# Three weight fills of the first expert pair in one-time buffers, other places for the bias and combination products, and an inversion in two PSUM banks

### What does this kernel compute?

```python
wy = lax.linalg.triangular_solve(eye + lower, jnp.broadcast_to(eye, lower.shape),
                                 left_side=True, lower=True, unit_diagonal=True)
...
def expert(acc, ew):
    w1, b1, w2, b2, g_col = ew
    hh = xt @ w1 + b1                       # w1: 1024 x 2048
    glu = jnp.minimum(hh[:, 0::2], SWIGLU_LIMIT)
    lin = jnp.clip(hh[:, 1::2], -SWIGLU_LIMIT, SWIGLU_LIMIT)
    y = ((lin + 1.0) * (glu * jax.nn.sigmoid(SWIGLU_ALPHA * glu))) @ w2 + b2   # w2: 1024 x 1024
    return acc + g_col[:, None].astype(y.dtype) * y, None

out, _ = lax.scan(expert, jnp.zeros_like(xt), (w_e1, b_e1, w_e2, b_e2, gate_w.T))
```

### What was edited?

The first pair's last three fills (21, 22 and 23) go to three one-time places outside the ring: the first 2048 columns of xnT, a stretch of the cross attention's output weights, and a stretch of the output weights' old room. They are asked for after the last projection (made 5) and after the last router product (logits 3). All later fills shift in the ring by three places. The first pair is written out ahead of the loop on every engine. The next pair's hidden bias products move from after the output products to ahead of the turning of the activation, and the next pair's second hidden block (k = 1) moves ahead of the combination products. The final gain's load goes to another place and waits for one thing more. In the inversion, all products share banks 0 and 1 (two sides of each); banks 2 and 3 take every second key turn of the first STEP_SCAN steps, which are the steps between the inversion's levels.

```diff
+    def key_banks(k, p):
+        return (5, 6) if p == 0 or k >= STEP_SCAN else (2, 3)
...
+            even, odd = key_banks(k, p)
+            moved = n if k >= STEP_SCAN else n - 1
             lat, krc = lat_slots[b % NSLOT], kr_slots[b % NSLOT]
-            if n > 0:
-                pe.wait_ge(sa["even_moved"], n)
+            if moved > 0:
+                pe.wait_ge(sa["even_moved"], moved)
             for j in range(2):
-                pe.transpose(ps[:, 5, j * P:(j + 1) * P], lat[:, tile, j * P:(j + 1) * P], ident)
-
-            pe.transpose(ps[:, 5, 2 * P:3 * P], krc[:, tile:tile + 2, :].rearrange("p i n -> p (i n)"), ident).then_inc(sa["even_turned"], 1)
-            if n > 0:
-                pe.wait_ge(sa["odd_moved"], n)
+                pe.transpose(ps[:, even, j * P:(j + 1) * P], lat[:, tile, j * P:(j + 1) * P], ident)
+
+            pe.transpose(ps[:, even, 2 * P:3 * P], krc[:, tile:tile + 2, :].rearrange("p i n -> p (i n)"), ident).then_inc(sa["even_turned"], 1)
+            if moved > 0:
+                pe.wait_ge(sa["odd_moved"], moved)
             for j in range(2):
-                last = pe.transpose(ps[:, 6, j * P:(j + 1) * P], lat[:, tile + 1, j * P:(j + 1) * P], ident)
+                last = pe.transpose(ps[:, odd, j * P:(j + 1) * P], lat[:, tile + 1, j * P:(j + 1) * P], ident)
...
-            of_heads = lambda bank: ps[:, bank, 0:H * CHUNK].rearrange("p (h n) -> p h n", h=H)
+            of_heads = lambda bank, side: ps[:, bank, side * H * CHUNK:(side + 1) * H * CHUNK].rearrange("p (h n) -> p h n", h=H)
             for t in range(2):
                 dve_chain.link(dve, level_part(dve, 1, t))
                 dve.wait_ge(x_turned, t + 1)
-                nc.vector.tensor_copy(Xc[:, t], of_heads(2 + t)).then_inc(x_ready, 1)
+                nc.vector.tensor_copy(Xc[:, t], of_heads(t, 1)).then_inc(x_ready, 1)
...
-            def block_of(bank, h, half):
-                return ps[half, bank, h * CHUNK:(h + 1) * CHUNK]
+            def block_of(bank, side, h, half):
+                place = (side * H + h) * CHUNK
+                return ps[half, bank, place:place + CHUNK]
 
             for t in range(2):
                 for h in range(H):
                     for half in HALVES:
-                        last = pe.matmul(block_of(2 + t, h, half), XTc[half, t, h, :], ident[half, half], start=True, stop=True)
+                        last = pe.matmul(block_of(t, 1, h, half), XTc[half, t, h, :], ident[half, half], start=True, stop=True)
...
+            pe.wait_ge(sa["even_moved"], 2 * STEP_SCAN)
+            pe.wait_ge(sa["odd_moved"], 2 * STEP_SCAN)
...
     left_1 = late_moe.take([P, D])
+    xe = late_moe.take([P, KD, P])
     glu = late_moe.take([P, D])
     lin = late_moe.take([P, D])
     sg = late_moe.take([P, D])
     aT = late_moe.take([P, KD, P])
+    AT_YE = late_moe.at
     ye = late_moe.take([P, D])
-    xe = late_moe.take([P, KD, P])
+    assert AT_YE + 2048 <= AT_WXO + KD * D
+    SPARE = 3
+    FIRST_SPARE = FILLS - SPARE
+    spare = (xnT[:, :, :].rearrange("p k n -> p (k n)")[:, 0:2048], arena[:, AT_YE:AT_YE + 2048], arena[:, AT_WOUT + 2048:AT_WOUT + 4096])
+    spare_full = [sem(f"spare{i}_full") for i in range(SPARE)]
+    spare_used = sem("spare_used")
...
-    nf = Arena(arena, AT_WOUT + 2048).take([P, D])
+    nf = Arena(arena, AT_LEFT_0).take([P, D])
...
+    def slot_of(n):
+        return (n - SPARE) % RING
+
+    def uses(it, n):
+        return it * 2 + (n // RING + (0 if n % RING < SPARE else 1))
+
+    def wait_weights(pe, it, n):
+        if type(it) is int and it == 0:
+            if n < FIRST_SPARE:
+                pe.wait_ge(full[n % RING], (n // RING + 1) * 16)
+                return ring[n % RING]
+            pe.wait_ge(spare_full[n - FIRST_SPARE], 16)
+            return spare[n - FIRST_SPARE]
+        pe.wait_ge(full[slot_of(n)], uses(it, n) * 16)
+        return ring[slot_of(n)]
+
+    def used_up(it, n):
+        if type(it) is int and it == 0:
+            return free[n % RING] if n < FIRST_SPARE else spare_used
+        return free[slot_of(n)]
...
             sp.wait_ge(mo["bias_ready"], 1)
             for n in (1, 2):
-                fill(sp, n, 0)
+                fill_first(sp, n)
+            sp.wait_ge(mo["made"], 5)
+            for i in range(2):
+                fill(sp, FIRST_SPARE + i, 0, spare[i], spare_full[i])
+            sp.wait_ge(mo["logits"], 3)
+            fill(sp, FIRST_SPARE + 2, 0, spare[2], spare_full[2])
 
             sp.wait_ge(mo["rounds"], 1)
+            sp.wait_ge(mo["parts_ready"], NT + 1)
             sp.dma_start(nf, norm_final.partition_broadcast(P)).then_inc(fn["gain"], 16)
             nr = n_rounds(sp)
-            with sp.Fori(0, nr * PAIRS - 1) as it:
+            for n in range(RING, FIRST_SPARE):
+                sp.wait_ge(free[n % RING], 1)
+                fill_first(sp, n)
+
+            def fill_later(it, n, e):
+                sp.wait_ge(free[slot_of(n)], uses(it, n) - 1)
+                fill(sp, n, e, ring[slot_of(n)], full[slot_of(n)])
+
+            for n in range(RING):
+                fill_later(1, n, 2)
+            with sp.Fori(1, nr * PAIRS - 1) as it:
                 e = sp.snap((it % PAIRS) * 2)
                 after = sp.snap(((it + 1) % PAIRS) * 2)
                 for n in range(RING, FILLS):
-                    sp.wait_ge(free[n % RING], it * 2 + 1)
-                    fill(sp, n, e)
+                    fill_later(it, n, e)
                 for n in range(RING):
-                    sp.wait_ge(free[n % RING], it * 2 + 2)
-                    fill(sp, n, after)
+                    fill_later(it + 1, n, after)
             final = last_pair(sp)
             for n in range(RING, FILLS):
-                sp.wait_ge(free[n % RING], final * 2 + 1)
-                fill(sp, n, NE - 2)
+                fill_later(final, n, NE - 2)
...
             def start_hidden(it):
 
-                expert_bias(it, 0, range(4))
                 pe.wait_ge(lp["xe_ready"], it + 1)
                 hidden(it, 0)
+                hidden(it, 1)
...
-            def output(it):
+            def output(it, after):
+                pe.wait_ge(lp["clipped"], it + 1)
+                expert_bias(after, 0, range(4))
                 pe.wait_ge(lp["act"], it + 1)
...
+            expert_bias(0, 0, range(4))
             start_hidden(0)
-            nr = n_rounds(pe)
-            with pe.Fori(0, nr * PAIRS - 1) as it:
-                hidden(it, 1)
+
+            def pair(it, after):
+                hidden(it, 2)
                 turn_gates(it)
-                for k in range(2, KD):
+                for k in range(3, KD):
                     hidden(it, k)
-                after = pe.snap(it + 1)
-
                 pe.wait_ge(lp["added"], it * ADDS + ADDS)
                 gather(after)
                 pe.wait_ge(lp["xe_ready"], it + 2)
-                output(it)
+                output(it, after)
                 start_hidden(after)
                 combine(it)
+
+            nr = n_rounds(pe)
+            pair(0, 1)
+            with pe.Fori(1, nr * PAIRS - 1) as it:
+                pair(it, pe.snap(it + 1))
```

More of the change, by code:

```diff
@@ L1089, in sampled_dve @@
                 dve.wait_ge(sa["scored"], k - 1)
-            nc.vector.tensor_copy(KT[:, k % 2, p, 3 * P:5 * P], ps[:, 6, 0:2 * P]).then_inc(sa["odd_moved"], 1)
+            nc.vector.tensor_copy(KT[:, k % 2, p, 3 * P:5 * P], ps[:, key_banks(k, p)[1], 0:2 * P]).then_inc(sa["odd_moved"], 1)
         if b > 0 and m == 1:
@@ L1101, in even @@
                 act.wait_ge(sa["scored"], k - 1)
-            nc.scalar.copy(KT[:, k % 2, p, 0:3 * P], ps[:, 5, 0:3 * P]).then_inc(sa["even_moved"], 1)
+            nc.scalar.copy(KT[:, k % 2, p, 0:3 * P], ps[:, key_banks(k, p)[0], 0:3 * P]).then_inc(sa["even_moved"], 1)
         if b < DEC:
@@ L1170, in _ @@
                     if m + 1 < LEVELS:
-                        nc.vector.tensor_tensor(Xc[:, t], Xc[:, t], of_heads(t), ALU.subtract)
-                    nc.vector.tensor_tensor(XTc[:, t], XTc[:, t], of_heads(2 + t), ALU.subtract).then_inc(x_ready, 1)
+                        nc.vector.tensor_tensor(Xc[:, t], Xc[:, t], of_heads(t, 0), ALU.subtract)
+                    nc.vector.tensor_tensor(XTc[:, t], XTc[:, t], of_heads(t, 1), ALU.subtract).then_inc(x_ready, 1)
                 for k in level_steps(m, True):
@@ L1226, in _ @@
                         for half in HALVES:
-                            last = pe.matmul(block_of(t, h, half), CTc[half, t, h, :], Xc[half, t, h, :], start=True, stop=True)
+                            last = pe.matmul(block_of(t, 0, h, half), CTc[half, t, h, :], Xc[half, t, h, :], start=True, stop=True)
                     last.then_inc(y_made, 1)
@@ L1235, in _ @@
                             if m + 1 < LEVELS:
-                                pe.matmul(block_of(t, h, half), XTc[half, t, h, :], Yc[half, t, h, :], start=True, stop=True)
```

(70 more changed lines are left out.)

### What did one profiled run look like?

One profiled execution on the slowest core, in us unless ns is written; L12 is line 12 of the kernel. 1 busy time (PEld: TensorE's weight loads), 2 busy tenths in 40 slices (PEclk: granted clock), 3 DMA queues, 4 the chain that ended last, 5 costly groups with the idle time before them and its releaser, 6 DMA issues.

```text
span 1497.2 us, 21274 instructions
## 1 busy us (share of the span) xinstructions
PE 1385.4 (93%) x8579; PEld 685.2 (46%) x8579; DVE 460.6 (31%) x1116; ACT 238.2 (16%) x428; POOL 42.5 (3%) x37
## 2 busy tenths in 40 slices
PE   8999899899998989999998989989989899899896
PEld 7667776554486453333333333333333333333332
DVE  1856643553024252122122112211221131122213
ACT  1053322321012440000000000100000001011002
POOL 0000111000000320000000000000000000000000
PEclk9999999999999999999999999999999999999999
DMA  9111534438365649999999999999999999999996
GB/s 366 39 37 74 198 143 148 184 151 328 141 253 172 237 191 422 425 426 424 427 424 424 427 425 425 427 424 426 426 423 428 424 424 427 424 426 426 424 427 244
DMA packets 96724, 490.69 MB, mean 328 GB/s; under 512 B 9307, under 2 KB 14527, under 8 KB 61626
## 3 DMA queue, kind: packets, MB, share of 16 engines
q1 hardware_dynamic: 94074, 468.89, 76.4%
q0 software_dynamic: 2304, 20.97, 3.6%
q10 hardware_dynamic: 296, 0.11, 0.0%
HBM read 484.01 MB, written 6.04 MB: 327 GB/s over the span
## 4 chain that ended last, share of the span: by engine, by line
PE 41%; DMA 17%; DVE 6%; issue 2%; SPq 1%; ACT 1%; POOL 1%; DVEq 0%
DMA arena<-in_w_e 16%; PE ps L1985 15%; PE ps L2021 15%; PE ps L2033 4%; PE ps L1975 2%; PE ps L2008 2%; DVE arena L2545 1%; DVE arena L2555 1%; DVE arena L2552 1%; DVE arena L2553 1%; PE ps L2049 1%; PE ps L2063 1%; SPq L1459 1%; DMA arena<-in_cache_mem_k 1%; PE ps L2037 1%
## 5 line engine op out<-in xcount | busy, mean ns | idle before, releaser
L1985 PE MATMUL ps<-arena 128*64 128x512 f32 x2048 | 454.5, 595 | 18.0 <-DMA arena<-in_w_e 17.4
L1985 PEld LDWEIGHTS ps<-arena 128*64 128x64 f32 x2048 | 145.3, 137 | 299.2 <-issue 297.7
L2021 PE MATMUL ps<-arena 128*64 128x512 f32 x960 | 226.1, 631 | 2.1 <-ACT arena L2233 2.1
L2021 PEld LDWEIGHTS ps<-arena 128*64 128x64 f32 x960 | 78.4, 147 | 147.8 <-issue 134.9
L2552 DVE TENSOR_SCALAR arena<-ps 128x1024 f32<-128x1024 f32 x15 | 18.4, 1224 | 292.3 <-PE ps L1985 292.3
L2564 DVE COPY arena<-ps 128x512 f32<-128x512 f32 x15 | 10.4, 691 | 228.5 <-PE ps L2021 228.5
L2231 ACT ACTIVATE arena<-arena 128x1024 f32<-128x1024 f32 x15 | 15.9, 1058 | 324.3 <-DVE arena L2552 324.3
L2570 DVE TENSOR_TENSOR res<-res,ps 128x512 f32<-128x512 f32 x60 | 41.2, 687 | 81.1 <-PE ps L2033 81.1
L2008 PE MATMUL ps<-cst,arena 128*128 128x128 f32 x120 | 22.8, 352 | 43.7 <-DVE arena L2545 43.7
L1968 PEld LDWEIGHTS ps<-arena 128*128 128x128 bf16 x768 | 49.4, 99 | 14.2 <-issue 12.2
L1742 PE MATMUL ps<-arena 128*128 128x512 f32 x128 | 55.8, 594 | 0.0
(11 more groups left out here) (552 smaller groups left out, 1532.7 us busy)
## 6 DMA issues: line engine op xcount, KB each, us to landing
arena<-in_w_e SPq DMA_DIRECT2D x384, 1024.0 KB, 17.8
arena<-in_w_in SPq DMA_DIRECT2D x8, 1380.0 KB, 17.8
arena<-in_cache_mem_k SPq DMA_DIRECT2D x8, 1024.0 KB, 8.7
arena<-in_w_out SPq DMA_DIRECT2D x2, 2048.0 KB
arena<-in_w_xk SPq DMA_DIRECT2D x1, 4096.0 KB, 16.2
arena<-in_w_xv SPq DMA_DIRECT2D x1, 4096.0 KB, 13.7
arena<-in_w_xq SPq DMA_DIRECT2D x1, 4096.0 KB, 23.0
arena<-in_cache_mem_v SPq DMA_DIRECT2D x1, 4096.0 KB, 16.2
```

Source lines behind the costliest of these rows:

```text
L1985: last = pe.matmul(ps[64 * x:64 * x + 64, c, :], xe[:, k, 64 * x:64 * x + 64], ring[n % RING][:, c * 512:(c + 1) * 512], start=False, stop ...
L2021: last = pe.matmul(ps[64 * x:64 * x + 64, 4 + c, :], aT[:, k, 64 * x:64 * x + 64], ring[(n + x) % RING][:, j * D + c * 512:j * D + (c + 1) ...
```

### How fast was the old version?

| what | value |
| --- | --- |
| time, median of 3 runs | 1498.06 us (1497.56 to 1500.62) |
| the profiled execution's own time, and its span | 1499.03 us, 1497.2 us |
| busy share: TensorE, VectorE, ScalarE, GpSimd | 93%, 31%, 16%, 3% |
| expert weight fills | 384 of 1024 KB, 17.8 us from issue to landing (median) |
| read from HBM | 484.01 MB, 327 GB/s over the span |
| DMA in the 40 slices of the span | 9 tenths and 422 to 428 GB/s in slices 16 to 39, 244 GB/s in the last |

### Faster or slower?

About level: a run takes 0.3% less time than it did.

The changed kernel takes 1494.7 us (median of 20 runs, 1490.96 to 1500.36) against 1499.55 us before (median of 20, 1494.03 to 1504.37). The ratio is 0.997, 95% interval 0.996 to 0.9981: faster by some 4.5 us (2.8 to 6.0), where 8.4 us were forecast. The medians differ by 4.85 us. The 20 runs before have a higher median than the three runs that the forecast started from (1498.06 us). The profiled execution has a span of 1494.2 us against 1497.2.

A forecast was written before the change was run, and what follows sets the result against it. The prediction took the weight stream (DMA at 425 GB/s) to bound the expert stage and TensorE the inversion. It summed 1498.06 - 7.4 (three fills) - 1.0 (inversion) = 1489.7 us, with 1486.5 to 1494.0 holding it 8 times in 10.

The forecast's parts named there:

- The term for the fills: Expert stage's weight stream: three fills of 2.47 us taken out, so it ends 7.4 us earlier if TensorE can follow.
- the starting point: Whole kernel before the change: 1498.06 us, the time from which the forecast subtracted its gains.
- The step that failed: Weight ring in the expert stage: shifted by the three fills it no longer holds, the queue should not run dry.
- The argument for it: Expert stage: TensorE can follow the earlier stream, since it waits for weights 17.4 us in all.
- The bias products inside the wait: Expert pairs: bias products run inside TensorE's 2.9 us wait per pair (43.7 us in 15 pairs); off the limit, worth nothing.
- The other part of the new order: Expert pairs: second hidden block ahead of the combination, held to be off the limit and worth nothing itself.
- The front term: Inversion, TensorE-limited: key turns wait 4.9 us for ScalarE's copies, 20 of 64 turns freed; 1 us back expected.
- The strongest other way: Expert stage: first hidden products about 8 us late, DMA idle as long again, ending near 1505 us; slower 0.04.

### Why was the prediction right about the stream and wrong about the ring?

**The main cause.** The changed kernel takes 1494.7 us against 1499.55. Its first pair's last three weight fills of 1 MB are loaded early, to places outside the ring of twelve buffers. That takes 3 x 2.47 = 7.4 us out of a weight stream that sets the end, as the prediction had it, and all three landed in a stretch that was empty before. But 4.3 us of that came back as idle DMA in the first two pairs: in the 70 us that begin 45 us behind the first hidden product the DMA moved 399 GB/s in place of 425. The stream had reached the limit of its twelve buffers and waited for TensorE to free one: the SyncE queue asked for no fill from 616.84 to 623.70 us, and TensorE ended the block that frees the next two places at 623.54. 7.4 - 4.3 = 3.1 us were left; from the first hidden product to the last landing the trace shows 924.96 us before and 921.70 us after, 3.3 us less. With one early fill instead of three there was no idle and the same stretch took 922.30 us; with two it took 921.50 us. The third fill was worth nothing that these profiles can tell (three profiles without an early fill agree to 0.4 us).

**From there to the time.** The forecast was 1489.7 us, 5.0 us below what was measured. The term for the fills, 7.4 us, measured 3.3, which is 4.1 us of the miss. Another 1.5 us are the starting point: the forecast took off from 1498.06 us, the median of three runs, and over 20 runs it is 1499.55. Against this, the medians moved by 1.6 us more than the stretch, where the prediction had 1.0 us ahead of the experts; that difference is far inside the interval of the gain (2.8 to 6.0 us).

**The step that failed** was "The ring shifts by the three fills that it no longer holds, so the queue should not run dry". The shift helps only the first round of the ring: fills 24 to 35 go to places that were last used 15 fills earlier; from fill 36 on a place was last used twelve fills earlier, as before the change. Being three fills further ahead then needs three more buffers, and the ring has none.

**The argument for it** was that TensorE waits for weights 17.4 us in all, so it can follow. That sum was real and in the wrong place. In the trace before, none of these waits lies between 560 and 700 us, where TensorE's two longest waits (waited for, us in total, times, longest us) are for other engines:

```profile
PE ps L2008 <- DVE arena L2545: 5.9, 2, 2.9
PE ps L2021 <- ACT arena L2233: 0.2, 1, 0.2
```

The waits for weights begin in the next stretch, from 700 to 850 us:

```profile
PE ps L1985 <- DMA arena<-in_w_e: 2.4, 3, 1.2
```

In the first pairs TensorE was still working off the lead that the stream had, so it could not free buffers faster. It catches up with the stream only later. The sum itself says little: it was 11.5 us with two early fills and 23.7 us with none, and the kernel that waited less had the shorter stretch by 3.1 us only. That TensorE's pace binds, and only where the stream has got ahead, is shown by two kernels. With three early fills, where TensorE's work in the first pair was shortened by 2.4 us by a combination of 32 columns in place of 512, the idle fell from 4.3 to 2.3 us and the stretch from 921.70 to 920.50. Where the combination was done twice with no early fill, 3.4 us more of TensorE's time cost the stretch nothing (924.97 us).

**The bias products inside the wait** were a second error, without weight in the sum. The prediction had the next pair's bias products run while TensorE waits 2.9 us per pair. They stand behind the wait for the next tokens, not in it: that wait is still there (46.0 us in 15 pairs, 43.7 before), the bias products follow it, and in the first pair the output products began at 594.94 us instead of 593.13. (The first hidden products are 0.2 us apart.) The other part of the new order, the second hidden block ahead of the combination, has a use that I had called none: it frees two pairs of buffers before the combination's 4.2 us. With the old order and three early fills the stretch was 922.60 us, 0.9 us longer than with the new one, with 4.9 us idle in place of 4.3.

**The front term** (1 us for the inversion in two banks) fits what is seen at its place, but what it is worth in the total can't be judged. From the first to the last start of the 160 products that open the inversion's levels (`y_made` in the kernel) it took 36.7 us before (156.7 to 193.4) and 35.8 after (155.3 to 191.1), and 35.5 to 36.3 us in all seven profiles with the two banks; before is a single profile. The way there was not the one in the sum. Of the 4.9 us that the key turns waited for ScalarE's copies only 0.9 lay from 153 to 196 us before; none is left, but one wait of 1.2 us for another of ScalarE's results stands there now, and the granted clock in the inversion was 0.98 after and 0.95 before, so part of the 0.9 us can be the clock's. How much of such a gain reaches the first hidden product is not seen: before, the wait for the last load of the cross keys lay between, and it lies there after too.

Chain of waits before:

```profile
464.30 1.94 PE ps L2049 x16
...
477.26 10.29 DMA arena<-in_cache_mem_k
```

Chain of waits after:

```profile
462.06 1.94 PE ps L2104 x16
...
475.02 11.93 DMA arena<-in_cache_mem_k
```

TensorE is 2.2 us sooner at 462 us, but the load lands at 486.95 us instead of 487.55, and only 0.6 us are left. At the first hidden product the two traces are level (555.75 and 555.96). With no early fill at all and the rest of the change in place the kernel took 1497.64 us against 1500.47, ratio 0.9981 (0.9966 to 0.9996), while its weight stretch was only 0.4 us shorter; so something ahead of the experts, or chance, is worth 0.2 to 4.7 us there. That part stays open.

**The strongest other way** that the prediction named was a first hidden product some 8 us late and a DMA left idle by ring waits for as long again, ending near 1505 us. The ring waits were the right thing, but put beside a delay that did not come, and with a chance of 0.04 for any slower outcome. What happened is its second half alone, at 4.3 us.

### What carries over to other kernels?

A stream that is bound by bandwidth gains from work taken out of it only as long as there are buffers for it to run ahead into. Before counting an early load as its full time, look at the stretch right behind it: if the consumer does not wait for data there, the consumer is the one behind, and the lead is limited to the ring. Where the consumer waits for data is a question of place, not of the sum. The Trainium skill, page "Perfetto Trace Analysis", section Identifying Performance Opportunities, says that a gap that repeats on the engine that should be saturated can mean too few buffers; here it was the DMA's gap, three times within 50 us, and with one early fill in place of three the gap was gone (0.2 us idle in place of 4.3).

### What did the runs show of the hardware?

The time of one and the same kernel varies by 10 us (before: 1494.03 to 1504.37 in 20 runs), and most of that arises ahead of the experts. Among the seven profiles of the changed kernel and its variants the first hidden product lies between 553.48 and 561.76 us. The stretch behind it varies far less: with the kernel before, three profiles are of kernels without an early fill, and they have 924.57, 924.96 and 924.97 us. In all eight profiles the last load of the cross keys lands between 484.70 and 491.48 us, and the first hidden product comes 67.9 to 70.3 us behind it, so most of the spread is there before that load.

TensorE's granted clock goes with it in part. Of the 20 runs of the changed kernel the four with a mean clock of 0.970 or more took 1491.08 to 1492.91 us, the four with 0.956 or less took 1494.34 to 1500.36. Within the run, from 270 to 310 us, it was 0.91 in the changed kernel:

```profile
270.00:310.00 40.00, 33.66 (x479) 20.80 (x468) 22.34 (x54) 11.01 (x20) 0.00 (x0) 0.91 0.31 113
```

and 0.74 in the one with no early fill, whose first hidden product came 5.8 us later:

```profile
270.00:310.00 40.00, 36.13 (x460) 22.97 (x458) 20.19 (x51) 10.65 (x19) 0.00 (x0) 0.74 0.31 113
```

The levels are 1.2 and 2.4 GHz, so 0.74 means that about half of that stretch ran at the lower one; TensorE was busy 36.13 us there, against 33.66, with fewer matmuls begun (460 against 479). One such stretch does not settle a run's time: the kernel with no early fill and the first combination done twice also had 0.91 there, and its first hidden product came at 559.51 us. How much of the spread is the clock's is not shown.
